# A fifth weight place in the expert stage of a two-block model kernel

## What was changed

The number of places goes from four to five, and expert i goes to place i % 5. The fifth is not allocated ahead of routing but at the start of `run_experts`, in SBUF that routing's scratch tensors have left. Routing still issues four experts; the fifth is the first thing that SyncE's queue issues in `run_experts`. A first visit to a place no longer has a wait for zero.

```diff
-SLOTS = 4
+SLOTS = 5
...
         for p in places:
-            self.gate.append(p[:, 0:KT * D_EXPERT].rearrange("p (k n) -> p k n", k=KT))
-            self.up.append(p[:, KT * D_EXPERT:2 * KT * D_EXPERT].rearrange("p (k n) -> p k n", k=KT))
-            self.down.append(p[:, 2 * KT * D_EXPERT:2 * KT * D_EXPERT + 2 * D].rearrange("p (k n) -> p k n", k=2))
+            self.add_place(p)
...
+    def add_place(self, p):
+        self.gate.append(p[:, 0:KT * D_EXPERT].rearrange("p (k n) -> p k n", k=KT))
+        self.up.append(p[:, KT * D_EXPERT:2 * KT * D_EXPERT].rearrange("p (k n) -> p k n", k=KT))
+        self.down.append(p[:, 2 * KT * D_EXPERT:2 * KT * D_EXPERT + 2 * D].rearrange("p (k n) -> p k n", k=2))
...
             sp.wait_ge(order_ready, 1)
-            for i in range(SLOTS):
+            for i in range(SLOTS - 1):
                 expert = experts.number(sp, slice(i, i + 1))
                 experts.load_gate_up(sp, i, expert)
                 experts.load_down(sp, i, expert)
...
     with ExitStack() as mem:
+        experts.add_place(c.sb(mem, f"expert_{SLOTS - 1}", [P, 3 * KT * D_EXPERT])[:, :])
         idx = c.sb(mem, "ex_idx", [P, 2], U32)
...
             def gate_up(i):
                 s, n = i % SLOTS, i // SLOTS
-                sp.wait_ge(first_used[s], n)
+                if n:
+                    sp.wait_ge(first_used[s], n)
                 experts.load_gate_up(sp, s, experts.number(sp, slice(i, i + 1)))
 
             def down(i):
                 s, n = i % SLOTS, i // SLOTS
-                sp.wait_ge(down_used[s], n)
+                if n:
+                    sp.wait_ge(down_used[s], n)
                 experts.load_down(sp, s, experts.number(sp, slice(i, i + 1)))
 
             released = [[i + SLOTS for i in unit if i + SLOTS < UNITS[LAST][0]] for unit in UNITS]
+            gate_up(SLOTS - 1)
+            down(SLOTS - 1)
             for i in released[0]:
                 gate_up(i)
...
-                places += [c.sb(ex, f"expert_{i}", [P, wide])[:, :] for i in range(1, SLOTS)]
+                places += [c.sb(ex, f"expert_{i}", [P, wide])[:, :] for i in range(1, SLOTS - 1)]
```

More of the change, by code:

```diff
@@ L2678, in run_experts @@
         TAIL = halves(LAST)
-        VISITS = N_EXPERTS // SLOTS
         @block.sync
```

## The program it belongs to

```python
def hierarchical_moe(h, w_router_group, w_router_expert, w_gate, w_up, w_down):
    # top-1 group of 8, then top-2 of the 8 experts in it
    ...
    weights = (g_w[:, None] * top_p).reshape(-1)
    expert_id = (g_idx[:, None] * EXPERTS_PER_GROUP + top_i).reshape(-1).astype(jnp.int32)
    order = jnp.argsort(expert_id)
    tok = order // TOP_K
    xs = ht[tok]
    group_sizes = jnp.zeros((N_EXPERTS,), jnp.int32).at[expert_id].add(1)
    gate = lax.ragged_dot(xs, w_gate, group_sizes)      # 64 experts, 1024 x 256 each
    up = lax.ragged_dot(xs, w_up, group_sizes)          # 64 experts, 1024 x 256
    y = lax.ragged_dot((jax.nn.silu(gate) * up).astype(xs.dtype), w_down, group_sizes)  # 256 x 1024
    y = y * weights[order].astype(y.dtype)[:, None]
    out = jnp.zeros_like(ht).at[tok].add(y)
    return out.reshape(b, s, d)
```

## Where the time went without the edit

| what | value |
|---|---|
| time, median of 3 runs | 3342.12 us (3340.7 to 3346.53) |
| the profiled execution: its time / its span | 3347.92 us / 3346.1 us |
| TensorE busy | 2961.7 us, 89% of the span |
| VectorE / ScalarE / GpSimd busy | 40% / 18% / 10% |
| moved by DMA | 356.81 MB, mean 107 GB/s |
| loads of expert weights | 64 each of gate, up and down, 1024.0 KB each |
| y rows read back by `combine`, first issue | 3305.17 us from the start |

### Profiler output for the unedited kernel

The page is one execution under the profiler, slowest core; times in us unless marked ns, Lnnn a source line. Parts: engine busy times, 40 slices in busy tenths (PEclk is TensorE's granted clock), DMA queues, the critical chain, the costliest instruction groups (busy, mean ns, idle before and its releaser), DMA issues. The chain is left out here.

```text
span 3346.1 us, 42393 instructions
## 1 busy us (share of the span) xinstructions
PE 2961.7 (89%) x17384; PEld 2237.1 (67%) x17384; DVE 1329.3 (40%) x2355; ACT 586.2 (18%) x1388; POOL 345.7 (10%) x511
## 2 busy tenths in 40 slices
PE   5988788999999999999999899898996948888883
PEld 4855566567777788888888788777875825455541
DVE  4645555822224442434343563553534431111114
ACT  2213214810000210100000341332011101111111
POOL 1011131000000100000000100442002101111112
PEclk8989899999999999999999899999998969999997
DMA  3100012011112111111111431001111148999995
GB/s 122 51 13 1 1 38 82 29 55 41 45 51 95 38 51 51 38 55 46 51 51 51 97 44 26 2 2 39 51 29 64 75 183 359 413 404 407 404 380 233
DMA packets 127057, 356.81 MB, mean 107 GB/s; under 512 B 14089, under 2 KB 58377, under 8 KB 109457
## 3 DMA queue, kind: packets, MB, share of 16 engines
q1 hardware_dynamic: 114320, 335.96, 27.8%
q0 software_dynamic: 10512, 16.80, 1.3%
q10 hardware_dynamic: 2032, 1.35, 0.1%
HBM read 343.18 MB, written 31.46 MB: 112 GB/s over the span
## 5 line engine op out<-in xcount | busy, mean ns | idle before, releaser
L427 PE MATMUL banks<-hT_upper,split_weights 128*128 128x512 f32 x2304 | 746.7, 401 | 14.8 <-PEq L193 8.3
L427 PEld LDWEIGHTS banks<-hT_upper,split_weights 128*128 128x128 f32 x2304 | 436.3, 189 | 117.5 <-issue 22.0
L418 PE MATMUL banks<-split_weights,hT_upper 128*128 128x512 f32 x1536 | 485.2, 397 | 22.6 <-DVE hT_lower L136 9.1
L427 PE MATMUL banks<-hT_lower,split_weights 128*128 128x512 f32 x1152 | 451.6, 392 | 0.0
L418 PEld LDWEIGHTS banks<-split_weights,hT_upper 128*128 128x128 f32 x1536 | 292.4, 192 | 86.1 <-issue 18.8
L418 PE MATMUL banks<-split_weights,uT_upper 128*128 128x512 f32 x1024 | 315.6, 389 | 0.0
L418 PE MATMUL banks<-split_weights,hT_lower 128*128 128x512 f32 x768 | 304.0, 396 | 0.0
L2769 PE MATMUL banks<-expert,ex_xT 128*64 128x256 f32 (+1 forms) x1536 | 253.2, 403 | 41.7 <-DMA expert<-in_w_up 22.7
L427 PEld LDWEIGHTS banks<-hT_lower,split_weights 128*128 128x128 f32 x1152 | 218.2, 189 | 55.1 <-issue 11.2
L2769 PEld LDWEIGHTS banks<-expert,ex_xT 128*64 128x64 f32 (+1 forms) x1536 | 160.5, 149 | 90.9 <-issue 55.1
L418 PEld LDWEIGHTS banks<-split_weights,uT_upper 128*128 128x128 f32 x1024 | 191.9, 188 | 39.7
(11 more groups left out here) (455 smaller groups left out, 3825.5 us busy)
## 6 DMA issues: line engine op xcount, KB each, us to landing
expert<-in_w_gate SPq DMA_DIRECT2D x48, 1024.0 KB, 11.5
expert<-in_w_up SPq DMA_DIRECT2D x48, 1024.0 KB, 18.2
expert<-in_w_down SPq DMA_DIRECT2D x48, 1024.0 KB, 20.9
raw_weights<-in_w_in SPq DMA_DIRECT2D x38, 1024.0 KB, 5.3
raw_weights<-in_w_up SPq DMA_DIRECT2D x16, 1024.0 KB, 5.3
raw_weights<-in_w_down SPq DMA_DIRECT2D x16, 1024.0 KB, 5.0
hT<-in_w_gate SPq DMA_DIRECT2D x16, 1024.0 KB, 10.1
hT<-in_w_up SPq DMA_DIRECT2D x16, 1024.0 KB, 16.7
```

The source lines that it names most:

```text
L418: last = pe.matmul(bank, acts[x][:, r * KT // 2 + k, m * P:(m + 1) * P].bitcast(F32R), w[y][:, k, :].bitcast(F32R), start=(r == 0 and k == ...
L427: last = pe.matmul(out, w[x][:, k, c0:c0 + P].bitcast(F32R), acts[y][:, k, t0:t0 + nt].bitcast(F32R), start=(k == 0 and x == y), stop=(k = ...
```

## Forecast, written ahead of the run

The prediction took the stage of the experts to be bound by its transfers. The early fifth load's 7.5 us and 3 us from later slack summed to 10.5 us won, to 3331.6 us, with 3324 to 3338 as the range.

## Timing with the edit

The kernel needs nearly the same time, 0.14% less.

| | before | with the fifth place |
|---|---|---|
| time, median of 22 runs each | 3345.81 us | 3341.93 us |
| ratio, 95% interval | | 0.9986 (0.9980 to 0.9992) |
| profiled execution, time / span | 3347.92 / 3346.1 us | 3342.67 / 3340.9 us |

The change makes the kernel 0.14% faster, 4.7 us by the ratio. The kernel before, run 22 times now, has its median at 3345.81 us, 3.7 us above the three runs known ahead of the prediction; so 3341.93 us is a gain over 3345.81 us and not over 3342.12 us. One of the 22 runs before took 8041.16 us; the ratio leaves it out, and without it the median is 3345.68 us. The forecast was 3331.6 us and 10.5 us won.

What follows compares the result with a forecast made beforehand.

Steps and rivals of the forecast that it cites:

- the prediction's two gains, 7.5 and 3 us: In the experts' stage: 7.5 us from loading the fifth expert early, 3 us from slack in later dips; sum 10.5 us.
- the stage is bound by its transfers: Experts' stage: 201 MB of weights, later DMA share 0.96 at 385 GB/s; TensorE loses 41.3 us in 11 waits for weights.
- the fifth expert fits into the hole behind the first four: Start of the experts' stage: the fifth expert's 3.15 MB take 7.5 us and fit into 9.1 us of idle DMA.
- these 7.5 us lie whole on the path to the end: After the early load: transfers run 7.5 us ahead to their end, and TensorE's waits for weights shrink by as much.
- a place more of slack closes later dips: Later in the experts' stage: dips lose 2 us over 50 us, the last units lose less; 3 us in all.
- The way to a slower kernel: Gathers of x delayed by contention and deeper queues: some 0.5 us in each of 36 units, 18 us, 3350 us; slower 0.05.

Runs made afterwards that it cites:

- run 22: Not a label but a count: the kernel before, with nothing changed, was run 22 times; median 3345.81 us.

## Review

### Why the gain was less than half of the forecast

**The main cause.** The fifth place with its early load would end TensorE's last wait for weights 8.4 us sooner, but it also puts one more 1 MB load ahead of the load for which TensorE waits last, and that gives 2.9 us back. With only that load moved back in the queue, the kernel with five places took 0.9975 of the time before in place of 0.9986, and the stage 574.9 us in place of 578.0 us (before: 582.5 us).

**The accounts.** At the end of TensorE's last wait for weights: 8.4 us ahead with the queue's order as before, 2.9 us lost by the order, so 5.5 us ahead. Then 1.0 us lost on TensorE in the tail. 8.4 - 2.9 - 1.0 = 4.5 us, the difference of the two stages (582.5 and 578.0 us), and 4.7 us by the ratio of the times. Of the 6.0 us between the forecast gain of 10.5 us and these 4.5, the order is 2.9 us, the tail 1.0 us, and 2.1 us are what the prediction's two gains, 7.5 and 3 us, were too large together.

**That the stage is bound by its transfers** was right: from 2820 to 3300 us TensorE's waits for up weights fell from 48.3 us (41.3 + 7.0) to 31.9 us (26.3 + 5.6), and the time fell with them, though by less. In the same stretch the waits for down weights rose from 8.6 to 16.5 us, and those of the gate and up matmuls for the turned x from 8.9 to 14.8 us.

**That the fifth expert fits into the hole behind the first four** was right. DMA shares of 0.37, 0.10 and 0.26 from 2756 to 2768 us became 1.02, 0.94 and 0.49. It must also be in the rotation: with the fifth filled early but every later load held back to the timing of four places, the stage took 582.2 us against 582.5 us before, and the hole came back one expert later, at 2760 to 2772 us with shares of 0.18, 0.13 and 0.29. The place is needed twice, to take the early load and to keep every later request one expert ahead.

**That these 7.5 us lie whole on the path to the end** is the step that failed. The prediction took every load to come sooner by the bytes of one expert, and put a change in the order of the requests at nothing. The bytes are indeed ahead, by some 5 MB or 11 to 12 us at 3240 us, but TensorE doesn't wait for bytes, it waits for up of expert 61, the second expert of its unit. With four places both experts of that unit are asked for together, when the unit with 56 and 57 has been used. With five, expert 60 is released by expert 55, which is a unit by itself, and 61 only by 56; in between the queue issues the down loads of 58 and 59. Down of 59 is needed only behind the gate and up matmuls of 60 and 61, but stands ahead. The place of one such load in the queue costs 2.9 us in the kernel with five places and 2.4 us in the one with four, where the same move raised the time to 1.0012 of before. This fits what the Trainium skill says in "DMA: Bandwidth & Descriptors", section "Queues, rings and completion order": the loads issued by SyncE share one ring on each DMA engine, and the descriptors in it are taken in order.

**That a place more of slack closes later dips, estimated at 3 us,** was right in its mechanism. A dip in the DMA share near 490 us after the first weight load, 0.77 over 10 us, is gone with five places (1.02), even when the fifth is filled late. With the same order in the queue in both, filled late it ends TensorE's last wait for weights at 536.6 us after the first load, against 540.7 us with four places: 4.1 us for the rotation alone. Filling it early as well gives 532.8 us, 3.8 us more, while the early load without the deeper rotation is worth 0.7 us (537.6 us against 538.3 us). So the two gains are not independent terms of a sum. Together they were worth 8.4 us with the order as before, and not 10.5.

**Why 11 to 12 us of bytes ended the wait no more than 8.4 us sooner.** Late in the stage the mean DMA share says little about when a load is complete, as it is a mean over 16 engines. From 3240 to 3250 us of the kernel after, it is:

```profile
3240.00:3250.00 10.00, 9.35 (x68) 4.79 (x63) 1.30 (x2) 1.59 (x4) 0.40 (x2) 1.00 0.47 182
```

Half of the DMA capacity is idle, and yet TensorE waits up to 3254.84 us for a load that was issued at 3232.94 us. The engines of the 16 that lag decide when a load is complete: the completions of the gate and up loads of expert 61 spread over 17.7 us, with four places over 11.5 us. Counted from the first weight load, the first of these completions comes 11.6 us sooner than with four places (515.1 against 526.7 us), the last only 5.5 us sooner (532.7 against 538.2 us): the engines that are ahead have run further ahead, and the load is not complete the sooner for it. With the one down load moved back, the last completion comes 2.9 us sooner and the first 0.5 us. That this lag is also what keeps the 8.4 us from being more is likely, but no run changes the lag alone. The Trainium skill, in "DMA: Bandwidth & Descriptors", section "Why a DMA increments its semaphore by 16 and not by 1", says that a load runs on up to 16 engines which finish independently and that only the full count means that all has landed; the trace agrees, with the 17.7 us.

**The tail.** After its last wait for weights TensorE sets the pace, and it took 45.2 us to the first read of y rows in place of 44.2 us. The granted clock, halved in the first microseconds behind the wait in both kernels, fell once more in the changed one, as these two windows of its profile show (the clock is the third column from the end):

```profile
3271.00:3273.00 2.00, 2.00 (x8) 0.63 (x6) 0.00 (x0) 0.00 (x0) 0.00 (x0) 0.63 0.55 197
3273.00:3275.00 2.00, 2.00 (x6) 0.49 (x4) 0.00 (x0) 0.60 (x1) 0.00 (x0) 0.51 0.09 37
```

A clock of 0.5 is 1.2 GHz in place of 2.4. Down matmuls of the unit took 1.06 us each there and 0.59 us in the kernel before, whose clock stayed at 1.00 in that unit. The unit's down matmuls took 5.2 us in place of 3.5 us, 1.7 us more, while the halved stretch right behind the wait was shorter and gave 0.7 us back; together the 1.0 us. This is read from the two traces; no run isolates it, and with the down load moved back the tail took 44.9 us without a second fall of the clock.

**The way to a slower kernel,** later gathers of x through contention, did not come about: a gather took 9.1 us to land after and 9.5 us before, a scatter of y 8.1 and 8.4 us.

**The base.** The predicted 3331.6 us started from 3342.12 us, the median of three runs; 22 runs of the same kernel give 3345.81 us. Of the 10.3 us by which the forecast lies under the measured 3341.93 us, the base is 3.7 us, and 10.5 us won in place of the 3.9 us between the two medians (4.7 us by the ratio) is the rest. The ratio of 0.9986 on 3342.12 us would be 3337.4 us, so the base carried the time beyond the end of the range at 3338 us; but the gain fell short whatever the base.

### What to carry to other kernels

One more buffer in a rotation of prefetches fills idle time of the transfers at the start and in later dips, if the stage is bound by transfers, and it must be in the rotation to keep what the early load won: here the early load alone gave 0.7 us, the rotation alone 4.1 us, both 8.4 us, each against four places with the same order in the queue. But it also changes which request stands behind which in the queue: find the load that the compute waits for last, and list what is issued ahead of it in both versions; a load there that is not yet needed costs about its whole transfer time, here 2.4 and 2.9 us for 1 MB, or 2.5 us at 417 GB/s. Vary the number of buffers and the order apart: the run that left the start unfilled showed 0.8 us for the rotation against the kernel before and 4.1 us at the last wait against four places in the same order, so the new order very likely hid most of what the rotation gave. Do not read spare DMA time late in a stage from the mean share of 16 engines, as the slowest of them decides.

### What the hardware showed that was not expected

The 16 DMA engines do not stay level in a long stream: for a pair of 1 MB loads the completions lie 3.0 us apart at the start of the stage and 11.5 us near its end with four places, 17.7 us with five. With no rows of x and y moved these last become 7.0 and 8.4 us, so the gathers and scatters make a good part of the lag; where the rest comes from was not tried. And taking 16.8 MB of rows away, 40 us at 417 GB/s, made the kernel 49 us faster (3345.04 to 3295.6 us), more than their bytes; that the uneven load on the engines is the reason is likely, but no run shows it by itself.
